# Hybrid encoder layer on eight cores: sample sequence of the attention in eight parts among the heads, first loads and squares in another order

**Profiler page.** One profiled execution on the slowest core, in us unless ns is written; L12 is line 12 of the kernel. 1 busy time (PEld: TensorE's weight loads), 2 busy tenths in 40 slices (PEclk: granted clock), 3 DMA queues, 4 the chain that ended last, 5 costly groups with the idle time before them and its releaser, 6 DMA issues. The chain is left out here.

```text
span 2493.4 us, 39055 instructions; the slowest of 8 cores (2478.3 to 2493.4 us)
## 1 busy us (share of the span) xinstructions
PE 2156.2 (86%) x13535; PEld 1255.3 (50%) x13535; DVE 943.8 (38%) x2101; ACT 776.6 (31%) x1383; POOL 313.0 (13%) x407
## 2 busy tenths in 40 slices
PE   0588888888879988888843989999999999999999
PEld 0333333344436554444422555666666666666666
DVE  0433332243202888888842553333333333200000
ACT  0334443344325777777642322111110110000000
POOL 1000000000010233333421341000000000000000
PEclk9999999999989999999965999999999999999999
DMA  9233323333162222222566794334335553155552
GB/s 175 98 93 100 99 79 102 92 90 100 49 117 54 60 69 68 60 61 60 94 111 125 166 207 113 68 72 79 70 68 92 101 98 68 45 124 124 124 124 69
DMA packets 95310, 234.78 MB, mean 94 GB/s; under 512 B 14096, under 2 KB 47376, under 8 KB 88464
## 3 DMA queue, kind: packets, MB, share of 16 engines
q0 software_dynamic: 28224, 119.55, 27.7%
q1 hardware_dynamic: 66896, 112.74, 14.7%
HBM read 308.26 MB, written 43.53 MB: 141 GB/s over the span
## 5 line engine op out<-in xcount | busy, mean ns | idle before, releaser
L1120 PE MATMUL pA<-hb,wg 128*128 128x364 bf16 (+1 forms) x2112 | 346.0, 317 | 0.0
L1132 PE MATMUL pC<-hb,wu 128*128 128x364 bf16 (+1 forms) x2112 | 346.0, 317 | 0.0
L1148 PE MATMUL pSS<-reg,mix 128*128 128x364 bf16 (+1 forms) x2112 | 324.6, 317 | 0.0
L1132 PEld LDWEIGHTS pC<-hb,wu 128*128 128x128 bf16 x2112 | 206.7, 98 | 117.8
L1148 PEld LDWEIGHTS pSS<-reg,mix 128*128 128x128 bf16 x2112 | 206.6, 98 | 117.8
L1120 PEld LDWEIGHTS pA<-hb,wg 128*128 128x128 bf16 x2112 | 206.4, 98 | 118.0
L535 PE MATMUL pS<-mix,reg 128*128 128x512 bf16 (+1 forms) x1152 | 250.2, 372 | 15.3 <-DVE knew L808 15.2
L540 PE MATMUL bk<-reg,mix 128*128 128x512 bf16 (+1 forms) x1056 | 254.4, 404 | 0.0
L1182 ACT ACTIVATE sg<-tg 128x364 f32<-128x364 f32 x132 | 66.8, 507 | 572.0 <-DVE tg L1226 572.0
L642 PE MATMUL bk<-hown,reg 128*128 128x390 bf16 (+1 forms) x1152 | 237.1, 320 | 9.0 <-DVE loc L872 9.0
L491 PE MATMUL bk<-reg,onesbs 128*128 128x128 bf16 (+1 forms) x528 | 43.9, 250 | 174.7 <-ACT reg L668 108.8
(11 more groups left out here) (136 smaller groups left out, 2333.9 us busy)
## 6 DMA issues: line engine op xcount, KB each, us to landing
reg<-x_ctx SPq DMA_DIRECT2D x32, 1024.0 KB, 6.1
wg<-w_gatec POOLq DMA_DIRECT2D x44, 512.0 KB, 5.6
wu<-w_upc POOLq DMA_DIRECT2D x44, 512.0 KB, 7.6
mix<-w_downc POOLq DMA_DIRECT2D x16, 1408.0 KB, 12.3
reg<-w_inc POOLq DMA_DIRECT2D x40, 512.0 KB, 9.5
reg<-x_ownT SPq DMA_DIRECT2D x16, 544.0 KB, 6.8
x_keep<-reg SPq DMA_DIRECT2D x16, 544.0 KB, 7.8
hb<-x_keep SPq DMA_DIRECT2D x16, 544.0 KB, 4.4
```

Source lines behind the costliest of these rows:

```text
L1120: ins = pe.matmul(pA[k % 2][:, :n], lhsT=wg[f % 3][:, kc, :], rhs=hb[:, kc, T0:T0 + n], start=kc == 0, stop=kc == 15)
L1132: ins = pe.matmul(pC[k % 2][:, :n], lhsT=wu[f % 3][:, kc, :], rhs=hb[:, kc, T0:T0 + n], start=kc == 0, stop=kc == 15)
L1148: ins = pe.matmul(pS[ct][:, :n], lhsT=wd[mo % 3][:, f, :], rhs=aT[:, f, T0:T0 + n], start=f == 0, stop=f == NF - 1)
```

**Starting point.**

- Three runs, us: 2641.01, 2500.05, 2549.16 (median 2549.16)
- The profiled execution: 2494.97 us
- Its span (first to last instruction, slowest core, core 5): 2493.4 us
- Spans of the eight cores: 2478.3 to 2493.4 us
- Busy: PE, DVE, ACT, POOL: 86%, 38%, 31%, 13%
- Start, to the first key matmul: 0 to 97.5 us
- Front: K and V jobs; sample and Q jobs: 97.5 to 705; to 807
- Attention: prompt units; sample units: 807 to 1252; to 1350
- Rear: 1364 to 2493

**Computes.**

```python
hn = rmsnorm(x, g_norm1); proj = hn @ w_in
q, k, v, gb, gc, hc = jnp.split(proj, ...)
q = rmsnorm(q, g_q); k = rmsnorm(k, g_k)
z = q @ k / sqrt(128)
log_1mb = where(mask, log_sigmoid(-z), 0)
after = cumsum(log_1mb, axis=keys, reverse=True) - log_1mb
w = where(mask, exp(log_sigmoid(z) + after), 0)
o_attn = w @ v
u = gc * hc
o_conv = gb * conv3_causal(u)
x = x + concat(rmsnorm(o_attn), rmsnorm(o_conv)) @ w_out
h2 = rmsnorm(x); x = x + (silu(h2 @ w_gate) * (h2 @ w_up)) @ w_down
```

**Modification.**

**Start.** x tile 0 is issued first, then four constants (onesb, gkT, gqT, g1T; semaphore s_c0), then x tile 1. The other ten have a semaphore of their own (s_c1), are issued by SP at job 12 and waited for at the start of the attention by PE, DVE and POOL. POOL waits for x tile 1 before the third key weight tile, for x tile 2 before the fifth, and for x tile 3 before the value weights.

**Squares.** sq stands one job earlier (not before job -1).

**Sample.** After each head stands a part of the sample's units: P = 16, 15, 14 after head 0, then two chunks after each head. Every part is a seq of its own (s = 2 to the sample's queries, h None, the part's number in seqs). At the end of parts 0 to 6 rest runs on the last unit too, ACT takes Exp of pR into fS (part 0) or exS, and the next seq's first triangle waits for that. In place of the copy DVE moves pO to oS (part 0) or multiplies it by fS and adds it to oS, then multiplies fS by exS; the last part adds into the buffer that attn_out reads. Values have three buffers instead of five, which makes room for fS, exS, oS and tS (F32, 128 x 512). Key and value loads are issued when the part that frees the buffer is done. fill covers all prompt units with their own share.

```diff
-        vc = [regf[:, 4096 + i * 2048:6144 + i * 2048].rearrange("p (m n) -> p m n", m=2) for i in range(5)]
+        vc = [regf[:, 4096 + i * 2048:6144 + i * 2048].rearrange("p (m n) -> p m n", m=2) for i in range(3)]
+        fS, exS, oS, tS = (regf[:, 10240 + i * 1024:11264 + i * 1024].bitcast(F32) for i in range(4))
...
-                put(base + step * i - 1, "sq", a)
+                put(max(base + step * i - 2, -1), "sq", a)
...
-        first_smp = len(units)
-        for P in range(16, -1, -1):
-            units.append(dict(seq=len(seqs), first=P == 16, last=P == 0, c0=0, P=P, h=None, s=2, mask=False))
-        seqs.append((None, 2))
+            part = range(16, 13, -1) if h == 0 else range(15 - 2 * h, 13 - 2 * h, -1)
+            for P in part:
+                units.append(dict(seq=len(seqs), first=P == part[0], last=P == part[-1], c0=0, P=P, h=None, s=2, mask=False))
+            seqs.append((None, h))
...
-        for it in range(first_smp - 6):
-            fill[it] = min({0: 7, 128: 6, 256: 5, 384: 4}[units[it]['c0']], 1152 - n)
-            if it == first_smp - 7:
-                fill[it] = 1152 - n
+        for it in range(NU):
+            if units[it]['h'] is not None:
+                fill[it] = {0: 7, 128: 6, 256: 5, 384: 4}[units[it]['c0']]
...
-            sp.dma_start(out=g1T[:], in_=d["g1T"][:, :]).then_inc(s_c0, 16)
             load_x(0)
+            for nm, t in first:
+                sp.dma_start(out=t[:], in_=d[nm][:, :]).then_inc(s_c0, 16)
             load_x(1)
-            for nm, t in consts[1:]:
-                sp.dma_start(out=t[:], in_=d[nm][:, :]).then_inc(s_c0, 16)
             for J in range(-1, NJ + 2):
+                if J == 12:
+                    for nm, t in later:
+                        sp.dma_start(out=t[:], in_=d[nm][:, :]).then_inc(s_c1, 16)
...
+            pool.wait_ge(s_x[1], 16)
             for h in range(2, 8):
+                if h == 4:
+                    pool.wait_ge(s_x[0], 32)
                 pool.dma_start(out=wk[h], in_=d["w_inc"][8 + h]).then_inc(s_wk[h], 16)
+            pool.wait_ge(s_x[1], 32)
...
-                    pool.wait_ge(s_S, first_smp + c)
+                    pool.wait_ge(s_S, unit_at[None, 2, 17 - c] + 1)
...
-                if c >= 5:
-                    pool.wait_ge(s_O, first_smp + c - 3)
+                if c >= 3:
+                    pool.wait_ge(s_O, unit_at[None, 2, 18 - c] + 1)
...
-                if it == first_smp - 24:
+                if it == 4:
...
+                for c in range(2, 16):
+                    if it == unit_at[None, 2, 17 - c] + 2:
+                        load_keys(c)
+                for c in range(3, 16):
+                    if it == min(unit_at[None, 2, 18 - c] + 5, NU + 2):
                         load_values(c)
...
                 if u['first'] and ui >= 1:
                     pe.wait_ge(s_R, ui)
+                    if units[ui - 1]['h'] is None:
+                        pe.wait_ge(s_ex, units[ui - 1]['seq'] // 3 + 1)
...
-                if not u['last']:
+                if not u['last'] or (u['h'] is None and u['P'] > 0):
...
+                if 0 <= it - 2 < NU and units[it - 2]['h'] is None and units[it - 2]['last'] and units[it - 2]['P'] > 0:
+                    g = units[it - 2]['seq'] // 3
+                    act.wait_ge(s_re, g + 1)
+                    if g >= 2:
+                        act.wait_ge(s_fm, g - 1)
+                    act.activation(out=exS if g else fS, in_=pR[:, :], func=AF.Exp).then_inc(s_ex, 1)
...
+                            dve.tensor_tensor(out=tS, in0=pO[:, :], in1=fS, op=ALU.mult).then_inc(s_oc, 1)
+                            dve.wait_ge(s_oc, sq + 1)
+                            dve.tensor_tensor(out=oS if g < 7 else o32[k % 2], in0=oS, in1=tS, op=ALU.add
+                                              ).then_inc(s_so if g < 7 else s_of, 1)
+                            if g < 7:
+                                dve.wait_ge(s_ex, g + 1)
+                                dve.tensor_tensor(out=fS, in0=fS, in1=exS, op=ALU.mult).then_inc(s_fm, 1)
```

More of the change, by code:

```diff
@@ L197, in cols @@
             return 128 if a < 32 else 64
-        s_c0 = sem("cs"); s_gq = sem("gq"); s_x = [sem("x0"), sem("x1")]; s_wk = [sem(f"wk{i}") for i in range(8)]; s_wv = [sem("wv0"), sem("wv1")]
+        s_c0 = sem("cs0"); s_c1 = sem("cs1"); s_gq = sem("gq"); s_x = [sem("x0"), sem("x1")]; s_wk = [sem(f"wk{i}") for i in range(8)]; s_wv = [sem("wv0"), sem("wv1")]
         s_wq = [sem(f"wq{i}") for i in range(8)]
@@ L276, in stage_front @@
             release += [(s_c, c + 1), (s_u, c + 1), (s_co, c + 1)]
-        consts = (("g1T", g1T), ("gqT", gqT), ("gkT", gkT), ("onesb", onesb), ("ident", identb), ("negT", negTb), ("negU", negUb),
+        first = (("onesb", onesb), ("gkT", gkT), ("gqT", gqT), ("g1T", g1T))
+        later = (("ident", identb), ("negT", negTb), ("negU", negUb),
                   ("maskp", maskpb), ("masks", masksb), ("gaT", gaT), ("gcT", gcT), ("cwT", cwT), ("scT", scT), ("g2T", g2T))
@@ L468, in m_pool @@
                         load_w(i)
-                if it == first_smp - 24:
-                    load_keys(0)
-                    load_keys(1)
-                    for c in range(5):
+                if it == 4:
+                    for c in range(2):
+                        load_keys(c)
+                    for c in range(3):
                         load_values(c)
[L474 to L478, removed]
+                for c in range(2, 16):
+                    if it == unit_at[None, 2, 17 - c] + 2:
+                        load_keys(c)
+                for c in range(3, 16):
+                    if it == min(unit_at[None, 2, 18 - c] + 5, NU + 2):
                         load_values(c)
-                if it >= 3 and units[it - 3]['last']:
-                    attn_out(units[it - 3]['seq'])
+                if it >= 3 and units[it - 3]['last'] and units[it - 3]['seq'] in n_out:
+                    attn_out(n_out[units[it - 3]['seq']])
         def a_pe(pe):
@@ L595, in rest @@
                 u = units[ui]; c0 = u['c0']
-                if not u['last']:
+                if not u['last'] or (u['h'] is None and u['P'] > 0):
                     pe.wait_ge(s_R, ui + 1)
-                    pe.matmul(pR[:, c0:512], lhsT=negUb[:, :], rhs=lg[ui % 2][:, c0:512], start=False, stop=True, skip_group_check=True)
+                    ins = pe.matmul(pR[:, c0:512], lhsT=negUb[:, :], rhs=lg[ui % 2][:, c0:512], start=False, stop=True, skip_group_check=True)
+                    if u['last']:
+                        ins.then_inc(s_re, 1)
             def output(ui):
@@ L617, in output @@
                     c = c_of(P)
-                    pe.wait_ge(s_cv[c % 5], 16 * (c // 5 + 1))
+                    pe.wait_ge(s_cv[c % 3], 16 * (c // 3 + 1))
                     for m in range(2):
                         for hh in range(8):
-                            ins = pe.matmul(pO[:, hh * 64:(hh + 1) * 64], lhsT=vc[c % 5][:, m, hh * 128:(hh + 1) * 128],
-                                            rhs=w[:, m, hh * 64:(hh + 1) * 64], start=False, stop=u['last'] and m == 1 and hh == 7)
+                            ins = pe.matmul(pO[:, hh * 64:(hh + 1) * 64], lhsT=vc[c % 3][:, m, hh * 128:(hh + 1) * 128],
+                                            rhs=w[:, m, hh * 64:(hh + 1) * 64], start=u['first'] and m == 0 and hh == 0, stop=u['last'] and m == 1 and hh == 7)
                 ins.then_inc(s_O, 1)
@@ L645, in conv @@
                         ins.then_inc(s_G, 1)
+            pe.wait_ge(s_c1, 16 * len(later))
             scores(0)
@@ L916, in m_dve @@
                         conv_gate(c)
[L917 removed]
+            dve.wait_ge(s_sum, NO)
             dve.wait_ge(s_csum, 24)
```

52 lines of the change are left out of this document (36 added, 16 removed).

**Outcome.** The median of four runs is 2294.11 us, against 2532.23 us for the kernel before on the same chip. The forecast was 2281. The profiled execution took 2294.23 us with a span of 2292.7, so 200.7 us of span went, where 214 were forecast.

What follows compares the result with a forecast made beforehand. Bounds: constants and loads at the start, waits for squares and slowed matmuls in front, key and value waits in the sample stretch. Span 2493.4 - 48 - 120 - 46 = 2279, plus 1.6: 2281 us; range 2245 to 2370.

Steps and rivals of the forecast that it cites:

- I take 12.5: Start: first sums at 12.5 us, from 11.55 for the square, as four small constants share engines with two weight tiles.
- I add 2.5 us to each: Start: 2.5 us extra for each load of x2 and x4; first key matmul at 49, 48 us saved.
- the outer bound: Start: with 13.9 us for both x tile loads, first key matmul at 61 and 37 us saved.
- The cover named for the value weights: Start: first value half lands by 63 us, first value job at 81, so 18 us of cover.
- some 1.5 us with each: Front: slow matmuls at 1.2 GHz expected to go with the waits, some 1.5 us for each wait.
- the lower bound, 63 for half of the waits gone: Front: 63 us saved if only the 14 key-job waits go (39) with their share of slow matmuls (24).
- the 2.5 taken: Attention: joining work, 2.4 us of VectorE, taken as 2.5 for each of seven carried parts, 17.5 in all.
- The end pays one add: End of attention: one add after the last exponential, 0.7 us, leaving 46 us saved.
- Late squares: Front rival: squares still late, value jobs clear by 0.04 us only; saving 63 instead of 120, 2338 us; chance 0.12.
- a sample gain eaten by joins and key tiles: Attention rival, listed second: joins and key tiles eat the sample gain; 2327 us if all 46 goes; chance 0.10.
- late value weights: Start rival: start stays bound by loads, value weights 20 us late, 2301 us; chance 0.04.
- clock lost in the rear: Rear rival: denser front and attention take clock from the rear; 2555 us at clock 0.70, slower; chance 0.02.

Runs made afterwards that it cites:

- Two kernels: Changed kernel with start loads reordered, sums of tiles 4 to 7 later, joins and tail edited: span 2288.0 us; changed kernel with only those sums later: span 2297.0 us.
- half-way kernel: Changed kernel with the squares of every second x tile put back to one job ahead of their sums: span 2367.8 us.
- kernel without loads: Kernel before with the new start and squares, sample at the end, key tiles beyond two and value tiles beyond five not loaded: span 2273.4 us.
- four-part kernel: Changed kernel with the sample sequence in four parts of 5, 4, 4 and 4 steps behind heads 1, 3, 5 and 7, instead of eight: span 2360.4 us.

**Why the prediction was right, and where it missed.**

**Start: mis-sized, 36.5 for 48.** Two choices failed. "I take 12.5" for the first sums: they came at 16.6, as g1T, 8 KB behind two tiny constants, landed 12.8 us after its issue, and TensorE waits for all four. Waiting for the ones alone, they started at 12.5. "I add 2.5 us to each" of two x tiles: the chain behind the first sums took 44.3 us, not 36.6; x tile 2 landed after some 9 us, and x tile 4, issued among the weights, after 14, near the long bound. The measured 61.0 is the outer bound given for that, but by chance: the bound has the sums at 12.5 and 13.9 us for both tiles. The cover named for the value weights held: all had landed by 83.5, and the first value job ran at 93.5 without a wait.

Beyond its size the term was put wrongly: start and front were added as if independent. Two kernels started the key matmuls at 45.7 and 47.9 and reached the narrow jobs within 1.1 us of the changed kernel. In the start the loads as a whole bind (full engines from 23 to 85 us); had the key matmuls come at 49, most of those 12 us would have been lost in the front.

**Front: right, 124 for 120.** All 28 waits went, the clock rose to 1.00, and the stretch took 483.4 us in the mean, where 480.6 of matmuls were worked out and 7 kept for late squares and slow matmuls. The equal share of the clock's fall put on each wait ("some 1.5 us with each") did not hold in the half-way kernel: half the waits bring some 28 of 38 us. So the lower bound, 63 for half of the waits gone, was too kind; that kernel saved 607.8 - 555.0 = 53 in the mean. The rule of the Trainium skill, "TensorE: Matmul & The Clock Gate", Part 1, by which dense matmuls on three or more cores of a die take it to 13/16 of its clock, is not borne out in the profiled execution. There the front and 640 us of the rear held 1.00 on all eight cores.

**Attention: total right, composition not.** At the end, loads cost 532.2 - 477.3 = 55 us, by the kernel without them. Spread out, they cost no wait, but the parts have a price. It is more than 490.0 - 477.3 = 12.7 us, as the kernel without loads still has head 7's burst, 61.2 - 55.3 = 5.9 us, which the change has spread out. So the parts cost some 18.6 us, 2.7 each of seven, close to the 2.5 taken. But the forecast took it as VectorE's work of joining, and that is 8.7; the other 10 us, probably the seven more switches from one sequence to the next, were not in its sum and are not shown apart. That the two come out even is chance. A step was 1.9 us, not 2.0; the first head with its part took 55.3 us, the others 60.2 to 63.7, under the 64 named as a sign of being wrong.

**Tail: 3 us more than forecast.** "The end pays one add" left out GpSimd, which works in order: head 7's output stands ahead of the sample's. Moving the last part gave 3.2 us back, as that step would have it. The rear was unchanged, 1128.2 us before and 1127.4 after in the mean over the cores.

**Rivals.** Late squares, a sample gain eaten by joins and key tiles, late value weights, and clock lost in the rear: none came. In the four-part kernel the second rival is seen at work: there key tiles cost far more than the joins saved.

**What to carry to other kernels.**

A short wait that recurs in a dense matmul stage costs its own length and, here, half as much again in clock; taking out half of the waits left most of that second cost. Work bound by its loads can be spread among work bound by engines, in pieces no longer than the buffers hold, and each piece pays for its joining and for the switch to it. Before a start is shortened by order alone, sum what all queues must bring: here most of what was gained ahead of that volume was waited for behind it. A difference of a few microseconds in one stage needs the mean over the cores, as the slowest core is another in each kernel.

**What the runs showed of the hardware that was not expected.**

- Constants of 0.5 KB and 8 KB landed 10.7 to 12.8 us after their issue beside large loads, and 13.5 to 16.4 from a queue of their own; the ones, 32 KB, in 7.0 and 7.9. In the kernel before, g1T, 8 KB and issued ahead of all x tiles, landed in 1.6.
- The granted clock of the front was 0.94 with 28 waits of 3 us and 0.94 to 0.96 from core to core with 14 of them; with none it was 1.00.
